# The search stage of a hybrid attention block: another order of work, searches ended in pieces, a third query slot

### Which function is being tuned?

```python
# I[t,s] = sum_h w[t,h] * relu(q_idx[t,h] . k_idx[s]), 16 heads of 64
rel   = relu(einsum('bqhd,bkd->bqhk', q_idx, k_idx))
score = einsum('bqh,bqhk->bqk', w_idx, rel)
score = where(chunk_allowed(q_pos, k_pos), score, -inf)
top_val, top_idx = lax.top_k(score, 256)
```

### What does the change do?

1. **The plan.** Costs and what a job comes after are set anew: each job has a duration and a delay until another engine sees its end; `Engines` keeps the engines' clocks, and doubles PE's costs in stretches where it takes its clock to be low. The stores (`store`, `kept_mask`) and the loads of weights (`weights`) are jobs of their own on POOL's queue, and POOL issues in that order. Evacuations come after the store that frees their buffer. All keys and the slack have new values.
2. **Ends of searches in pieces.** The `mask` job becomes five jobs, between which the plan may put others. The start becomes two jobs.
3. **Three query slots.** `IQU` is 3.
4. **Steps by one product.** The 24 powers of one half are made once, and each search's steps are one product of them with its range.

```diff
-INDEX_LATENCY, INDEX_SLACK = 0.15, 0.12
-REST_FROM, REST_PACE, REST_LOAD, ROUNDS = 102.09, 1.0, 9.0, 0.2
-INDEX_PLACES = dict(evac=50.6, evac_lo=49.92, relu=-1.01, mm=-1.08, index=-1.64, add=0.48, chain0=0.58, lo=-0.51, chain1=0.76,
-                    keep=-1.78, split=-1.67)
+INDEX_SLACK = 0.0776
+REST_FROM, REST_PACE, ROUNDS, INDEX_MASK = 55.48, 0.304, -94.116, 2.53
+INDEX_PLACES = dict(index=-192.28, relu=-476.24, add=-11.58, chain0=-46.97, chain1=-70.11, keep=-249.63, split=222.78,
+                    lo=252.07, mm=-180.81, evac=98.46, evac_lo=-62.27, store=-310.36, kept_mask=-374.33,
+                    weights=-286.23)
-IQU = 2
-FIRST_LOADS, FIRST_WEIGHTS = 10.0, 6.0
+IQU = 3
+FIRST_LOADS = 10.0
+class Engines:
+    SEEN = dict(PE=0.055, ACT=0.037, DVE=0.035, Q=0.1)
...
+    def run(self, job, begin):
+        cost = job.cost
+        if job.engine == "PE":
...
+            if self.half:
+                cost *= 2
...
+        job.begin = begin
+        job.end = self.clock[job.engine] = begin + cost
+        job.seen = job.end + job.late
@@ indexing_streams
-        freed.append(put(chain, Step("mask", "DVE", 1.2 + 6.6 * size, k + 1 + ROUNDS, [last], block=b, k=k)))
+        for part, cost in enumerate((0.47 + 1.045 * size, 0.19 + 1.045 * size, 0.19 + 2.085 * size,
+                                     0.25 + 1.045 * size, 0.09 + 1.045 * size)):
+            after = [(last, 0.0)] + ([(freed[k - 1], 0.0)] if part == 1 and k else [])
+            last = put(chain, Step("mask", "DVE", cost, 0.08, k + 1 + ROUNDS + INDEX_MASK, after, part=part, **more))
+        freed.append(last)
+        masks.append(put("kept_mask", Step("kept_mask", "Q", 0.55, 3.0, k + 1 + ROUNDS, [(last, 0.0)], **more)))
...
+            evac = put("evac", Step("evac", "ACT", 0.48 if full else 0.57, 0.12, where,
+                                    [(mm, 0.0)] + ([(stores[m - 2], 0.0)] if m >= 2 else []), tile=tile, g=g, n=m))
...
+            stores.append(put("store", Step("store", "Q", 0.55 if full else 2.15, 2.4, where, [(ends[m], 0.0)], tile=tile,
+                                            g=g, n=m)))
@@ indexing, gpsimd
-                    if job.kind == "evac" and job.tile in FULL_TILES:
+                    if job.kind == "store" and job.tile in FULL_TILES:
-                    elif job.kind == "evac_lo":
-                        pool.wait_ge(s_elo, job.n_lo)
+                    elif job.kind == "store":
+                        pool.wait_ge(s_elo, job.after[0][0].n_lo)
-                    elif job.kind == "mask":
+                    elif job.kind == "kept_mask":
                         pool.wait_ge(s_mask, job.k + 1)
-                    if job.kind == "lo" and job.n + 1 < len(REST_TILES):
-                        load_w(job.n + 1)
+                    elif job.kind == "weights":
+                        load_w(job.n)
@@ indexing, vector
+                then(nc.vector.memset(powers[:, 0:1], -1.0))
+                at = 1
+                while at < TOPK_ROUNDS:
+                    more = min(at, TOPK_ROUNDS - at)
+                    then(nc.vector.tensor_scalar(powers[:, at:at + more], powers[:, 0:more], 2.0 ** -at, None, ALU.mult))
+                    at += more
...
-                        then(nc.vector.memset(row[0:DH, length - DH:length], -BIG))
-                        then(nc.vector.tensor_scalar(steps[:, q, 0:1], col(TK_R), -1.0, None, ALU.mult))
-                        at = 1
-                        while at < TOPK_ROUNDS:
-                            n = min(at, TOPK_ROUNDS - at)
-                            ins = nc.vector.tensor_scalar(steps[:, q, at:at + n], steps[:, q, 0:n], 2.0 ** -at, None,
-                                                          ALU.mult)
-                            at += n
-                            if at < TOPK_ROUNDS:
-                                then(ins)
-                        ins.then_inc(s_thr[q], 1)
+                        nc.vector.memset(row[0:DH, length - DH:length], -BIG)
+                        nc.vector.tensor_scalar(steps[:, q, :], powers[:], col(TK_R), None, ALU.mult).then_inc(s_thr[q], 1)
...
+                        elif job.part == 1:
+                            dve.wait_ge(s_v, searched[q])
+                            if job.k:
+                                dve.wait_ge(s_mask, job.k)
+                            nc.vector.tensor_scalar(col(TK_NEED), col(TK_N), float(TOPK - length), None, ALU.add)
+                            searched[q] = mark(nc.vector.scalar_tensor_tensor(out=tied, in0=row, scalar=col(TK_LO), in1=under,
+                                                                              op0=ALU.is_ge, op1=ALU.mult))
+                        elif job.part == 2:
+                            dve.wait_ge(s_v, searched[q])
+                            searched[q] = mark(nc.vector.tensor_tensor_scan(out=row, data0=tied, data1=tied, initial=0.0,
+                                                                            op0=ALU.add, op1=ALU.max))
```

More of the change, by code:

```diff
@@ L663, in indexing_streams @@
[L663 to L666, removed]
+                after = [(read[n - 2], 0.0)] if n >= 2 else []
+                if unit not in last_of_unit and unit >= IQU:
+                    after.append((last_of_unit[unit - IQU], 3.1))
+                score = put("index", Step("score", "PE", max(0.165, 0.887 * width / 1000), 0.163, key, after, **more))
@@ new lines, in indexing_streams @@
+                last_of_unit[unit] = score
+                relu = put("relu", Step("relu", "ACT", 0.048 + 0.836 * width / 1000, 0.12, key,
+                                        [(score, 0.0)] + ([(added[n - 2], 0.0)] if n >= 2 else []), **more))
+                once = 0.13 + 1.04 * width / 1000 if h else 0.1 + 0.55 * width / 1000
+                add = put("add", Step("add", "DVE", once, 0.09, key,
+                                      [(relu, 0.0)] + [(x, 0.0) for x in (freed[k - 3:k - 2] if k >= 3 else [])], **more))
@@ L667, in indexing_streams @@
+                read.append(relu)
+                added.append(add)
                 n += 1
         if b >= SPLIT:
-            freed.append(put("keep", Step("keep", "Q", 4.0, k + 1, [add], block=b, k=k, n=n)))
+            freed.append(put("keep", Step("keep", "Q", 0.55, 4.0, k + 1, [(add, 0.0)], block=b, k=k, n=n)))
             continue
         chain = f"chain{k % 2}"
-        last = put(chain, Step("start", "DVE", 2.2 + 1.1 * size, k + 1, [add], block=b, k=k, n=n))
+        more = dict(block=b, k=k)
@@ L673, in indexing_streams @@
+        last = put(chain, Step("start", "DVE", 0.16 + 1.045 * size, 0.06, k + 1, [(add, 0.0)], n=n, **more))
+        last = put(chain, Step("steps", "DVE", 0.85, 0.08, k + 1, [(last, 0.0)], **more))
         for r in range(TOPK_ROUNDS):
@@ L681, in indexing_streams @@
-    units = []
+            after = [(last, 0.0)] + ([(masks[k - 2], 0.0)] if r == 0 and k >= 2 else [])
+            last = put(chain, Step("count", "ACT" if on_act else "DVE",
+                                   (0.277 if on_act else 0.13) + (0.834 if on_act else 1.045) * size, 0.1 if on_act else 0.083,
+                                   where, after, r=r, on_act=on_act, **more))
+            lower = (r + 1) % 8 == 7
+            last = put(chain, Step("judge", "DVE", 0.505 if lower else 0.314, 0.08, where, [(last, 0.0)], r=r, on_act=on_act,
+                                   last=lower, **more))
@@ L711, in indexing_plan @@
     streams = indexing_streams()
+    engines = Engines(False, 0.0)
     plan, at = [], {name: 0 for name in streams}
-    clock = dict(PE=0.0, ACT=0.0, DVE=0.0, Q=0.0)
-    unit_end = {}
     def ready(job):
[L717 to L727, removed]
-                return None
[L729 to L735, removed]
+        seen, t = engines.SEEN[job.engine], 0.0
+        if job.kind == "score" and job.unit < IQU:
+            t = FIRST_LOADS
+        for other, more in job.after:
+            if other.seen is None:
+                return None
+            t = max(t, other.seen + more + seen)
         return t
@@ L746, in indexing_plan @@
                 continue
-            begin = max(t, clock[job.engine])
+            begin = max(t, engines.clock[job.engine])
             order = (int(begin / INDEX_SLACK), job.key)
@@ L754, in indexing_plan @@
         at[name] += 1
-        job.end = clock[job.engine] = begin + job.cost
-        if job.kind == "score":
-            unit_end[job.unit] = job.end
+        engines.run(job, begin)
         plan.append(job)
@@ L761, in indexing_plan @@
     for job in plan:
[L762 removed]
+        if job.kind in ("steps", "judge"):
             marks[job.k % 2] += 1
[L764 removed]
+        if job.kind in ("count", "mask"):
             job.marks = marks[job.k % 2]
```

139 lines of the change are left out of this document (86 added, 53 removed).

### Where does the old version spend its time?

One profiled execution on the slowest core, in us unless ns is written; L12 is line 12 of the kernel. 1 busy time (PEld: TensorE's weight loads), 2 busy tenths in 40 slices (PEclk: granted clock), 3 DMA queues, 4 the chain that ended last, 5 costly groups with the idle time before them and its releaser, 6 DMA issues. The chain is left out here.

```text
span 3528.7 us, 44735 instructions
## 1 busy us (share of the span) xinstructions
PE 3215.3 (91%) x15808; PEld 2589.9 (73%) x15808; DVE 2505.4 (71%) x4762; ACT 1860.6 (53%) x3101; POOL 427.3 (12%) x690
## 2 busy tenths in 40 slices
PE   5998988988987889989889989999989999999998
PEld 4787767876755666767667778778878878888787
DVE  6444788888875676777868667878788775665676
ACT  4313777877766778878787633432242223222232
POOL 0011122101200000000000000022112120000231
PEclk9999999999985999989999999999999999999999
DMA  6575433323336432211211236354444445664555
GB/s 226 165 234 139 116 104 101 89 69 99 108 123 160 109 93 50 49 47 41 54 25 37 73 127 216 129 190 141 157 162 150 154 175 195 244 224 167 195 214 199
DMA packets 330637, 471.76 MB, mean 134 GB/s; under 512 B 25328, under 2 KB 217024, under 8 KB 330032
## 3 DMA queue, kind: packets, MB, share of 16 engines
q1 hardware_dynamic: 280576, 305.09, 28.8%
q0 software_dynamic: 49840, 163.83, 13.7%
HBM read 311.84 MB, written 156.98 MB: 133 GB/s over the span
## 5 line engine op out<-in xcount | busy, mean ns | idle before, releaser
L2363 PE MATMUL m_ps<-m_h,w_hi 128*128 128x512 f32 x1792 | 558.1, 393 | 19.5 <-DVE w_lo L1965 10.3
L2363 PEld LDWEIGHTS m_ps<-m_h,w_hi 128*128 128x128 f32 x1792 | 337.8, 189 | 95.4 <-DVE w_lo L1965 15.9
L921 PE MATMUL isps<-ki,iq 128*128 128x512 f32 (+3 forms) x1216 | 308.1, 389 | 69.5 <-ACT spare L951 51.8
L1029 DVE SCALAR_TENSOR_TENSOR rank<-spare,iw,rank 128x1024 f32<-128x1024 f32 (+5 forms) x330 | 329.8, 1021 | 58.1 <-ACT spare L951 53.9
L2376 PE MATMUL m_ps<-w_hi,a_hi 128*128 128x512 f32 x896 | 350.1, 391 | 6.3 <-DVE w_lo L2194 3.4
L2363 PE MATMUL m_ps<-m_h,w_lo 128*128 128x512 f32 x896 | 350.9, 392 | 0.0
L2376 PE MATMUL m_ps<-w_lo,a_hi 128*128 128x512 f32 x896 | 349.9, 390 | 0.0
L2376 PE MATMUL m_ps<-w_hi,a_lo 128*128 128x512 f32 x896 | 349.7, 390 | 0.0
L921 PEld LDWEIGHTS isps<-ki,iq 128*128 128x128 f32 x1216 | 231.2, 198 | 144.7 <-issue 39.2
L951 ACT ACTIVATE spare<-isps 128x1024 f32<-128x1024 f32 (+5 forms) x352 | 276.7, 818 | 65.8 <-PE isps L921 51.5
L2861 PE MATMUL tps<-ident,probs 128*128 128x128 f32 x1632 | 240.4, 290 | 58.2 <-DVE probs L3077 54.7
(11 more groups left out here) (294 smaller groups left out, 6646.0 us busy)
## 6 DMA issues: line engine op xcount, KB each, us to landing
w_raw<-in_w_ff SPq DMA_DIRECT2D x136, 512.0 KB, 5.4
dram_aop<-a_out POOLq DMA_DIRECT2D x224, 256.0 KB, 2.6
a_lo<-dram_aop SPq DMA_DIRECT2D x56, 1024.0 KB, 5.4
queries<-dram_proj SPq DMA_DIRECT2D x128, 256.0 KB, 4.3
iq<-dram_proj SPq DMA_DIRECT2D x224, 128.0 KB, 3.0
ada_w<-in_w_ada POOLq DMA_DIRECT2D x16, 1024.0 KB, 6.6
dram_proj<-r_ev_hi POOLq DMA_DIRECT2D x104, 128.0 KB, 2.7
dram_proj<-r_ev_lo POOLq DMA_DIRECT2D x104, 128.0 KB, 2.8
```

The costliest lines, as they stand in the source:

```text
L921: mm = nc.tensor.matmul(sps[:, job.n % 2, a:b], iq[:, job.unit % IQU, job.head % 2, part, :], ki[:, job.c * SCH + a:job.c * SCH + b], star ...
L1029: nc.vector.scalar_tensor_tensor(out=dst, in0=got, scalar=w, in1=dst, op0=ALU.mult, op1=ALU.add).then_inc(s_acc, 1)
L2363: mm = nc.tensor.matmul(ps[:, b], w[:, w1_slot(n, j), k, :], hop[:, j, h, :, k, :], start=fresh and k == 0 and i == 0, stop=k == KH - 1 an ...
```

### How long did it take before?

| what | value |
|---|---|
| median of 3 runs | 3531.5 us (3530.02 to 3533.46) |
| span of the profiled execution | 3528.7 us |
| PE busy | 3215.3 us, 91% |
| DVE busy | 2505.4 us, 71% |
| ACT busy | 1860.6 us, 53% |
| this stage | from about 293 to 1036 us of the span |
| PE, DVE, ACT busy in it | 667.3, 598.5, 548.2 us |

### What was predicted before the run?

PE leads the stage but loses 130 of 743 us in places, against a floor of 613. Terms 27 + 12 + 14 + 15 + 2 - 8 = 62 us took 3531.5 to 3469.5 us; range 3436 to 3514.

### Did it help?

The kernel now needs 2.6% less time.

The changed kernel takes 3438.4 us (3437.9 to 3440.6), the kernel before, measured beside it, 3531.3 us: 0.974 of it, 95% interval 0.972 to 0.975, or 93 us less (87 to 98). The forecast was 3469.5 us, in a range of 3436 to 3514; the result lies 2.4 us inside that range, at its lower end.

A forecast was written before the change was run, and what follows sets the result against it.

The forecast's parts named there:

- Ends in pieces: DVE's ends of searches: splitting them takes 27 of PE's 31.9 us of waits behind them off; bounds 15 and 32.
- stores as jobs: POOL's queue: stores placed where masks are ready free ACT's evacuations; 12 us of PE's waits for `spare`, bounds 0 and 20.
- Three slots: Query loads released one unit earlier: 14 of PE's 15.9 us of waits for queries go; bounds 8 and 16.
- Clock: PE's clock in the stage: fewer idle stretches, fewer falls; 15 us come back, bounds 5 and 22.
- Steps: DVE's search steps: six instructions become one, 10 us of DVE over ten searches; 2 us gain, bounds 0 and 8.
- The new plan: Order of the stage: a fixed order with drifting jobs makes waits of its own; 8 us charged, bounds 0 and 30.
- the three idle terms: PE's waits in the stage: 27 us for ends in pieces, 12 for stores as jobs, 14 for three slots.
- Attention: Behind the changed stage: later stages keep work and order and only begin earlier; over 3 us change in length would show error.
- near the floors: Rival: PE at 98% of its floor's rate plus 20 us start, stage 645 us, gain 98, 3433 us; chance 0.12.
- DVE's pace holds: Rival: DVE can't be fed beyond about 83%; at 84% the stage takes 721 us, gain about 20, 3511 us; chance 0.15.
- ACT held by stores: Rival: POOL stands at a store or mask, ACT waits at evacuations; stage 27 us longer, 3558 us; chance 0.08.

The follow-up runs named there:

- b_pieces: The kernel before with only the end of a search split into five jobs, under the old planner with old costs and keys: 3536.1 us, ratio 1.0009.
- b_slots: The kernel before with only three query slots, in kernel and plan (two byte tiles cut to make room): 3532.1 us, ratio 0.9994.
- early: The changed kernel with scores beginning earlier (head weights loaded first, keys in two parts), plan keys and slack fitted anew: 3435.9 us, 0.9727 of the kernel before.
- b_pool: The kernel before with only POOL's stores and loads issued by planned ends of what they wait for: 3521.8 us, ratio 0.9969.

### Why was the prediction right, and where it was off?

The way and the mechanism were right: PE lost time in places, not by rate, and the places named are those that went. The size was short by 31 us. The result lies outside 3445 to 3495, the forecast's own range, and inside the whole range by 2.4 us only, so the range held by little. By the prediction's own steps:

- **Ends in pieces, 27 us, and stores as jobs, 12 us.** Both were taken out of PE's waits for the ReLU, 39 of 51.8 us; 44.7 went. The division between them isn't borne out: POOL's order gave 0 in the changed order and 1.0 us of stage in the old one, with ACT's waits on stores at 58.0 of 70.0 us. The pieces in the changed order spare PE 28.3 us of waits for the ReLU, close to the 27, but with the waits for low parts and the slower products the stage 54.
- **Three slots, 14 us.** Waits for queries fell by 12.5 us, and the slot is worth 14.3 us of them in the fixed order. Right in size, but only with an order that uses it: alone it gave nothing.
- **Clock, 15 us of at most 22.** This term was mis-sized. The same 2876 products kept PE busy 27.4 us less, beyond the upper bound of 22. Only the first window is below 1.00 now, 0.88 over 27 us or 3.2 us lost, where the earlier trace rows and its like summed to 33. I took a share of the later falls to remain, and in the windows read none did.
- **Steps, 2 us.** The old step instructions take 9.9 us over ten searches, the new ones 2.6 with the powers, so 7 us of DVE's work went, not 10; the rest of its 15.6 us less busy time wasn't taken apart. What the steps are worth to the stage wasn't tried alone. The 0.20 us against 0.15, from which I took a price of the waits between vector instructions, compared a spacing with a duration, and no row has such a chain without waits.
- **The new plan, a charge of 8 us.** This is the step that failed, in sign; the clock above was the largest term in error of size. I took a fixed order to be a source of new waits and gave no price to a better fit. PE's idle time in the stage fell by 58.3 us, against the 53 of the three idle terms and the 45 that the charge left of them; the charge was never paid. With the old keys alone 65 us are lost.
- **Attention, 0 us.** It became 6.6 us shorter. A later stage that changes by more than 3 us was one of the prediction's signs of being wrong, and it came true. Two signs of being right were missed as well: the stage ends at 950 us and not near 974, and PE's waits for queries are 3.4 us, not under 3.

So the sum comes out by what was measured as 58 (idle) + 27 (faster products) + 7 (attention) = 92 of 92. Of the 31 us that the forecast missed, some 11 are idle time (the charge most of all), 12 the clock and 7 attention.

Of the rivals, "near the floors" (stage 645, 3433 us, chance 0.12) lies 5 us from the result and the forecast 31; the outcome is nearer to this rival than to the forecast. Its argument against, that DVE would need 94% throughout, was true of 645 us; at 655 us it had 579 us of its work in the 640 us from its first add, 90%. "DVE's pace holds" is refuted: 580 to 780 has DVE at 89% where it was 83%. "ACT held by stores" too: 13.3 us of such waits in all. That the size came out within the range at all was in part luck: with the same edits and the old keys the gain is 28 us under the new costs and 16 us under the old ones, and pieces or slots alone give none. The prediction read the gain off the waits that the edits name, and it should have asked whether the order puts other work there, since in `b_pieces` and `b_slots` the named wait went or the adds came earlier, and another wait took its place.

What remains open: why the old keys leave products over. That PE idles while products of the rest are to be had is plain from the windows; which job held them back wasn't taken apart. Open is also how the gain divides between plan and edits. The losses found (65, 57 and 19 us) sum to more than the whole gain, so they overlap, and no run fits the keys anew to the work without the edits, or without one of them. Such a kernel could come near the changed one.

### What carries over to other kernels?

Where three engines are each 80 to 90% full and work in an order fixed beforehand, a wait taken away is worth something only if the order has work ready for that place and if the streams still end together: look at where each stream ends, not at the sum of the waits. To know what one edit of such a change is worth, take it away in two ways. With the order kept, the loss is what that order needs the edit for, and it can be far too large (57 us for the pieces). Planned anew with unchanged keys, the loss mixes in a plan that doesn't fit: all four such variants lost 23 us or more, whatever they changed, while `early`, with its keys fitted anew, lost nothing. The smaller of the two losses is a bound on the worth (24 us for the pieces, 19 for the slot); only keys fitted without the edit would give the worth itself. Idle time of PE can also slow its products: with the ends in one piece 36.5 us of idle time went with 17.4 us of longer products, half as much again.

### What did the runs show of the hardware that was not expected?

Attention, with the same instructions in the same order, took 987.2 us in the profile of the kernel before and 977.1 to 984.5 in the profiles of the other thirteen kernels. In `b_pool` it began only 1.0 us earlier than in the kernel before, and took 6.7 us less. Whether that comes of when it begins isn't shown: each of these is one execution, and executions of one and the same kernel differ as much (`b_slots` 3526.2 to 3536.3 us, `b_pieces` 3531.8 to 3544.1). The granted clock goes with it. In two windows of 200 us at the same distance from attention's start it is 0.97 and 0.92 in the kernel before (from 1300 and 1500 us) and 0.99 and 0.94 in the changed one (from 1214.8 and 1414.8), which is 8 us of full clock; the windows after these give back 2. Why it falls at other places isn't shown.
